# Gate and up projections of two SwiGLU layers as seven block products instead of eight, with the sums of weight blocks on GpSimd

**Trace summary.** How to read it: one execution, slowest core, us unless ns; L and a number is a source line. 1 busy time by engine, 2 the same in 40 slices (tenths; PEclk the granted TensorE clock), 3 DMA queues, 4 the chain that set the end, 5 groups by cost and what they waited for, 6 DMA issues and landing times.

```text
span 3323.4 us, 49297 instructions
## 1 busy us (share of the span) xinstructions
PE 3058.0 (92%) x19991; PEld 2866.3 (86%) x19991; DVE 1266.6 (38%) x1979; ACT 943.3 (28%) x1631; POOL 344.2 (10%) x342
## 2 busy tenths in 40 slices
PE   5999959999999999999888688988789999999999
PEld 5999938899999999998787567776379999999999
DVE  5112752443322323342031677775054332232232
ACT  4212414331101101231323576663042211111110
POOL 0000130000100101000000344442000100000010
PEclk9999969899999999999889699998789999999999
DMA  3110043011111111112410000002221111111113
GB/s 148 58 45 20 2 147 122 31 38 51 44 51 44 42 53 44 42 53 77 135 35 17 1 2 1 2 1 64 90 83 38 51 44 51 45 43 46 51 42 130
DMA packets 64341, 173.37 MB, mean 52 GB/s; under 512 B 7473, under 2 KB 28095, under 8 KB 63055
## 3 DMA queue, kind: packets, MB, share of 16 engines
q1 hardware_dynamic: 49512, 153.18, 13.7%
q10 hardware_dynamic: 14664, 17.90, 1.7%
HBM read 157.25 MB, written 17.99 MB: 53 GB/s over the span
## 4 chain that ended last, share of the span: by engine, by line
PE 70%; DVE 6%; issue 3%; DVEq 2%; ACT 2%; SPq 2%; DMA 1%; POOL 0%; POOLq 0%; ACTq 0%
PE ps L350 58%; PE ps L2397 1%; PE ps L1881 1%; PE ps L2354 1%; PE ps L2341 1%; PE ps L1455 1%; PE ps L2343 1%; DVE jf L2508 1%; SPq L1851 1%; SPq L1852 0%; DVEq L2263 0%; DMA kTw<-win_k 0%; PE ps L1422 0%; PE ps L2218 0%; PE ps L1448 0%
## 5 line engine op out<-in xcount | busy, mean ns | idle before, releaser
L350 PE MATMUL ps<-h_hi,w_hi 128*128 128x344 f32 x3360 | 725.3, 325 | 36.4 <-DVE h_lo L409 12.7
L350 PE MATMUL ps<-h_lo,w_hi 128*128 128x344 f32 x3360 | 718.8, 323 | 0.0
L350 PE MATMUL ps<-h_hi,w_lo 128*128 128x344 f32 x3360 | 714.4, 321 | 0.0
L350 PEld LDWEIGHTS ps<-h_hi,w_hi 128*128 128x128 f32 x3360 | 571.0, 190 | 43.5 <-issue 34.0
L350 PEld LDWEIGHTS ps<-h_lo,w_hi 128*128 128x128 f32 x3360 | 574.2, 191 | 0.0
L350 PEld LDWEIGHTS ps<-h_hi,w_lo 128*128 128x128 f32 x3360 | 564.8, 190 | 0.0
L300 DVE TENSOR_TENSOR w_lo<-w_raw,w_hi 128x1024 fp32r<-128x1024 f32 (+1 forms) x202 | 303.5, 1503 | 257.1 <-ACT w_hi L294 256.9
L294 ACT ACTIVATE w_hi<-w_raw 128x1024 fp32r<-128x1024 f32 (+1 forms) x202 | 208.3, 1032 | 492.6 <-PE ps L350 432.4
L1654 POOL TENSOR_TENSOR f_silu<-f_silu,nb_r 128x1032 f32<-128x1032 f32 x44 | 107.4, 2442 | 1740.8 <-ACT f_silu L1618 1740.8
L1577 DVE TENSOR_TENSOR xT<-xT,ps 128x1032 f32 (+1 forms) x64 | 78.7, 1229 | 448.9 <-PE ps L350 448.9
L350 PE MATMUL ps<-hid_hi,w_hi 128*128 128x344 f32 x1056 | 224.1, 321 | 0.0
(11 more groups left out here) (495 smaller groups left out, 3632.1 us busy)
## 6 DMA issues: line engine op xcount, KB each, us to landing
w_raw<-w_gu SPq DMA_DIRECT2D x88, 512.0 KB, 3.6
w_raw<-w_dn SPq DMA_DIRECT2D x32, 448.0 KB, 3.2
w_raw<-w_a SPq DMA_DIRECT2D x27, 512.0 KB, 3.7
xT<-xT SPq DMA_DIRECT2D x2, 4128.0 KB, 16.7
w_raw<-w_o SPq DMA_DIRECT2D x16, 512.0 KB, 3.7
w_raw<-w_dn SPq DMA_DIRECT2D x16, 512.0 KB, 3.6
pages<-cmp SPq DMA_DIRECT2D x64, 128.0 KB, 2.5
w_raw<-w_b SPq DMA_DIRECT2D x9, 512.0 KB, 3.7
```

The source lines that it names most:

```text
L350: mm = pe.matmul(ps[:, 3 * slot + c, 0:cut], w[:, slot, k * P:(k + 1) * P], a[:, k, c * cut:(c + 1) * cut], start=(k == 0 and w is w_hi an ...
```

**Starting point.**

- time, median of 3 runs (lowest to highest): 3328.36 us (3317.64 to 3331.23)
- span of the profiled execution: 3323.4 us
- TensorE matmul busy: 3058.0 us, 92% of the span, 19991 matmuls
- TensorE weight load busy: 2866.3 us, 86%, 19991
- VectorE busy: 1266.6 us, 38%
- ScalarE busy: 943.3 us, 28%
- GpSimd busy: 344.2 us, 10%
- mean granted clock of TensorE: 0.950 of full speed

**Task.**

```python
def rmsnorm(x, g):
    xf = x.astype(jnp.float32)
    y = xf * lax.rsqrt(jnp.mean(xf * xf, axis=-1, keepdims=True) + EPS)
    return (y * g.astype(jnp.float32)).astype(x.dtype)

def swiglu(h, w_gu, w_down):
    gu = h @ w_gu
    return (jax.nn.silu(gu[..., :D_FF]) * gu[..., D_FF:]) @ w_down

def run_trunk(x, q_pos0, mem_kv, init_states, build_ctx, prm):
    states = []
    ctx = None
    rows = None
    for l in range(DEPTH):
        h = rmsnorm(x, prm['g_mix'][l])
        if l < N_A_LAYERS:
            p = h @ prm['w_in_a'][l]
            mix, st = mlstm_mixer(p, init_states[l], prm['b_if'][l], prm['g_hnorm'][l])
            states.append(st)
        else:
            j = l - N_A_LAYERS
            p = h @ prm['w_in_b'][j]
            mix = nsa_mixer(p, q_pos0, ctx, prm['g_q'][j], prm['b_gate'][j], prm['rel_table'])
        mem_o = mem_attn(p[..., -MEM_W:], mem_kv[l], prm['g_mem_q'][l])
        x = x + jnp.concatenate([mix, mem_o], axis=-1) @ prm['w_out'][l]
        x = x + swiglu(rmsnorm(x, prm['g_ffn'][l]), prm['w_gu'][l], prm['w_down'][l])
        if l == N_A_LAYERS - 1:
            rows = kv_rows(x, prm['g_kv'], prm['w_kv'], prm['g_k_slc'], prm['g_k_win'])
            ctx = build_ctx(*rows)
    new_states = tuple(jnp.stack([st[i] for st in states]) for i in range(3))
    return x, new_states, rows
```

**Modification.** Two gate tiles (or two up tiles) now form one piece: 256 output features by 1024 contraction rows by 1032 tokens, cut in two along each axis. Instead of eight products of blocks (128 features, 512 rows, 516 tokens) the piece takes seven, by Winograd's form of Strassen's scheme. Each product is four contraction chunks times three high and low products times two matmuls of 258 tokens: 168 matmuls for a piece, where two tiles before took 144 of 344 tokens.

The four sums and differences of token blocks (`t1` to `t4`) are made once for each layer, on VectorE and GpSimd, around the end of the output projection and within the first piece. The four sums of weight blocks are made for each piece on GpSimd, from the raw weights. The seven weight blocks ("units", 128 x 512) go through a ring of three slots, each split into high and low by ScalarE and VectorE as before. The seven products go to three pairs of PSUM banks, with accumulation in place where the scheme adds products; ScalarE copies four results out of PSUM, and VectorE adds four others to the copies. Silu and the two scalings now work on both gate tiles at once in SBUF.

The order is also new: after each up piece and the next gate piece come the eight down tiles of one hidden pair (18 matmuls of 344 tokens each) and are added to `xT`; the last down piece takes two pairs. So `xT` is added to 80 times in a layer where it was 24 times. The number of down matmuls stays. A loop goes eight times over an up, a gate and a down piece. Host code lays the weights out in the order of use. The core of the diff, with helper classes, loads and the norm's part left out:

```diff
...
 FF = 2816
 FT = FF // P
-FCUT = [0, 8, 15, 22]
+HT = N // 2
+HC = N // 4
+FP = FT // 2
 EPS = 1e-6
...
-        hid_hi = place("hid_hi", [P, 8, N], F32R, at=arena)
-        hid_lo = place("hid_lo", [P, 8, N], F32R, at=arena + 32 * N)
-        f_silu = place("f_silu", [P, N], at=arena + 64 * N)
-        f_t = place("f_t", [P, N], at=arena + 68 * N)
-        assert arena + 72 * N <= arena_end
+        f_hid = place("f_hid", [P, 2, 2, N], F32R, at=arena + 48 * N)
+        f_hid_z = place("f_hid_z", [P, 2, 2, N], F32R, at=arena)
+        b11 = place("b11", [P, 2, 4, HT], F32R, at=arena)
+        t1 = place("t1", [P, 2, 4, HT], F32R, at=arena + 16 * N)
+        b21 = place("b21", [P, 2, 4, HT], F32R, at=arena + 32 * N)
+        h_start = x_end
+        b22 = place("b22", [P, 2, 4, HT], F32R, at=h_start)
+        t2 = place("t2", [P, 2, 4, HT], F32R, at=h_start + 16 * N)
+        t3 = place("t3", [P, 2, 4, HT], F32R, at=h_start + 32 * N)
+        t4 = place("t4", [P, 2, 4, HT], F32R, at=h_start + 48 * N)
+        tmp = place("tmp", [P, 8, HT], at=arena + 48 * N)
+        g_b = place("g_b", [P, 2, N], at=arena + 64 * N)
+        u_b = place("u_b", [P, 3, HT], at=arena + 76 * N)
+        assert arena + 76 * N + 12 * HT <= arena_end
+        s_ab = place("s_ab", [P, 2, 512], at=rows2_at)
...
+        XA, XB = (4, 0), (0, 4)
+        YB, ZB = 6, 2
+        def x_bank(b):
+            return (XA if b.kind == "g" else XB)[b.l]
+        def half(bank):
+            return ps[:, bank:bank + 2, 0:HC]
+        def two(ap):
+            return ap.rearrange("p (c t) -> p c t", c=2)
+        def triple(b, i):
+            bank = (XB if (i % 2 == 0) != (b.kind == "z") else XA)[b.l]
+            return 3 if bank else 0
+        quads = ((0, 0, 0), (0, 1, 2), (1, 1, 1), (1, 0, 0))
+        def gate_quad(i):
+            m, t, _ = quads[i]
+            return g_b[:, m, t * HT:(t + 1) * HT]
+        def up_quad(i):
+            return u_b[:, quads[i][2], :]
+        def hid_quad(b, i, which):
+            m, t, _ = quads[i]
+            return (f_hid_z if b.last else f_hid)[:, which, m, t * HT:(t + 1) * HT]
+        def unit_source(b, n):
+            if b.kind in "dz":
+                return f_raw[b.l][b.slot(n // 2)][:, 512 * (n % 2):512 * (n % 2) + 512]
+            if n in (2, 4):
+                return s_ab[:, 0, :]
+            if n in (3, 6):
+                return s_ab[:, 1, :]
+            return f_raw[b.l][b.slot(n // 5)][:, (0, 512, 0, 0, 0, 512)[n]:][:, 0:512]
+        def unit_hi(act, b, n):
+            if b is None:
+                return
+            if not (b.first and b.kind == "g" and n < 3):
+                act.wait_ge(f_pe, b.unit(n - 2))
+            if b.kind in "dz":
+                act.wait_ge(f_in[b.slot(n // 2)], b.landed(n // 2))
+            elif n in (2, 3, 4, 6):
+                act.wait_ge(f_sum, b.quad({2: 1, 3: 2, 4: 3, 6: 4}[n]))
+            else:
+                act.wait_ge(f_in[b.slot(n // 5)], b.landed(n // 5))
+            act.activation(f_ring[b.l][(b.u0 + n) % 3][:, 0, :], unit_source(b, n), ACT.Copy).then_inc(f_hi, 1)
+        def unit_lo(dve, b, n):
+            if b is None:
+                return
+            if not (b.first and b.kind == "g" and n < 3):
+                dve.wait_ge(f_pe, b.unit(n - 2))
+            dve.wait_ge(f_hi, b.unit(n + 1))
+            to = f_ring[b.l][(b.u0 + n) % 3]
+            dve.tensor_tensor(to[:, 1, :], unit_source(b, n), to[:, 0, :].bitcast(F32), ALU.subtract).then_inc(f_lo, 1)
...
+        def pair_act(act, b, nb, pb):
+            def copied(i, bank):
+                to = gate_quad(i) if b.kind == "g" else up_quad(i)
+                act.activation(two(to), half(bank), ACT.Copy).then_inc(e_a, 1)
+            for n in range(7):
+                if not (b.first and b.kind == "g" and n == 0):
+                    unit_hi(act, *ahead(b, nb, n + 2))
+                if n == 0 and pb:
+                    tail_act(act, pb)
+                if n == 2:
+                    act.wait_ge(f_pe, b.unit(2))
+                    if b.kind == "g":
+                        if b.first:
+                            act.wait_ge(n_add, 8 * (n_at[norm_of[b.l]] + 1))
+                        else:
+                            act.wait_ge(f_m, b.part(4, 0))
+                    elif not (b.first and b.l == 0):
+                        act.wait_ge(hid_ready, b.part(4, 0))
+                    copied(0, YB)
+                    if b.kind == "u":
+                        hid_hi(act, b, 0)
+                if n == 3:
+                    act.wait_ge(f_pe, b.unit(3))
+                    copied(2, ZB)
+                if n == 4:
+                    act.wait_ge(f_pe, b.unit(4))
+                    copied(1, x_bank(b))
+                if n == 5 and b.kind == "u":
+                    hid_hi(act, b, 1)
+                if n == 6:
+                    act.wait_ge(f_pe, b.unit(6))
+                    if b.kind == "u":
+                        act.wait_ge(hid_ready, b.part(4, 1))
+                    copied(3, YB)
+                    if b.kind == "g":
+                        silu(act, b, 0)
+                if b.first and b.kind == "g":
+                    entry_act(act, b.l, n)
+        def silu(act, b, m):
+            act.wait_ge(f_g, b.part(2, m + 1))
+            act.activation(g_b[:, m, :], g_b[:, m, :], ACT.Silu).then_inc(f_s, 1)
+        def hid_hi(act, b, i):
+            act.wait_ge(f_m, b.part(4, i + 1))
+            act.activation(hid_quad(b, i, 0), up_quad(i), ACT.Copy).then_inc(f_h, 1)
...
+        def entry_dve(dve, l, n):
+            g = f"g_ffn{l}"
+            if n == 1:
+                for i in range(4):
+                    dve.wait_ge(o_hi, 28 * l + (12, 14, 15, 16)[i])
+                    dve.tensor_tensor(t2[:, 1, i, :], tmp[:, 4 + i, :], t2[:, 0, i, :].bitcast(F32), ALU.subtract).then_inc(o_lo, 1)
+            if n == 2:
+                for i in range(4):
+                    dve.wait_ge(o_hi, 28 * l + 17 + i)
+                    dve.scalar_tensor_tensor(out=b22[:, 1, i, :], in0=xT[:, 4 + i, HT:], scalar=G(g, 4 + i),
+                                             in1=b22[:, 0, i, :].bitcast(F32), op0=ALU.mult, op1=ALU.subtract).then_inc(o_lo, 1)
+            if n == 3:
+                for i in range(4):
+                    dve.wait_ge(o_t3, 4 * l + i + 1)
+                    dve.scalar_tensor_tensor(out=tmp[:, 4 + i, :], in0=xT[:, 4 + i, 0:HT], scalar=G(g, 4 + i), in1=tmp[:, 4 + i, :],
+                                             op0=ALU.mult, op1=ALU.subtract).then_inc(o_c, 1)
+            if n == 4:
+                for i in range(4):
+                    dve.wait_ge(o_hi, 28 * l + 21 + i)
+                    dve.tensor_tensor(t4[:, 1, i, :], tmp[:, 4 + i, :], t4[:, 0, i, :].bitcast(F32), ALU.subtract).then_inc(o_lo, 1)
...
+        def added(dve, b, i, bank, ended, copies):
+            to = two(gate_quad(i) if b.kind == "g" else up_quad(i))
+            dve.wait_ge(f_pe, b.unit(ended))
+            dve.wait_ge(e_a, b.quad(copies))
+            dve.tensor_tensor(to, to, half(bank), ALU.add).then_inc(e_c, 1)
+        def gated(dve, b, i):
+            dve.wait_ge(f_r, b.part(2, 1 + (i > 1)))
+            dve.tensor_tensor(up_quad(i), up_quad(i), gate_quad(i), ALU.mult).then_inc(f_m, 1)
+        def hid_below(dve, b, i):
+            dve.wait_ge(f_h, b.part(4, i + 1))
+            dve.tensor_tensor(hid_quad(b, i, 1), up_quad(i), hid_quad(b, i, 0).bitcast(F32), ALU.subtract).then_inc(hid_ready, 1)
+        def pair_dve(dve, b, nb, pb):
+            for n in range(7):
+                if n == 0 and pb:
+                    ends_dve(dve, pb)
+                if n == 2:
+                    added(dve, b, 0, x_bank(b), 2, 1)
+                    if b.kind == "u":
+                        dve.drain()
+                        gated(dve, b, 0)
+                if n == 5:
+                    added(dve, b, 1, ZB, 5, 3)
+                    if b.kind == "u":
+                        dve.drain()
+                        gated(dve, b, 1)
+                if not (b.first and b.kind == "g" and n == 0):
+                    unit_lo(dve, *ahead(b, nb, n + 2))
+                if pb and pb.kind == "u" and n == 0:
+                    gated_ends(dve, pb)
+                if pb and pb.kind == "u" and n == 1:
+                    hid_ends(dve, pb)
+                if b.kind == "u" and n in (3, 6):
+                    hid_below(dve, b, n // 6)
+                if b.first and b.kind == "g":
+                    entry_dve(dve, b.l, n)
+        def ends_dve(dve, b):
+            if b.kind == "d":
+                down_added(dve, b, KC - 1)
+                return
+            added(dve, b, 2, x_bank(b), 7, 2)
+            added(dve, b, 3, x_bank(b), 7, 4)
+        def gated_ends(dve, b):
+            dve.drain()
+            gated(dve, b, 2)
+            gated(dve, b, 3)
+        def hid_ends(dve, b):
+            hid_below(dve, b, 2)
+            hid_below(dve, b, 3)
```

(206 more changed lines are left out.)

314 lines of the change are left out of this document (274 added, 40 removed).

**After the run.** New time over old: 0.9858, so faster.

The changed kernel takes 3279.01 us (median of 4 runs, 3274.1 to 3282.34) against 3326.45 us of the kernel before beside it: ratio 0.9858, 95% interval 0.984 to 0.9876. It is 47 us or 1.4% faster, where 78 to 80 us were forecast; the time lies inside the stated range of 3215 to 3300 us.

What follows compares the result with a forecast made beforehand. TensorE was taken as the limit in the feed-forward parts, so number and width of matmuls set the time: 3328 - 110 (matmul time) + 30 (new waits) = 3248 us, range 3215 to 3300; faster 0.85, same 0.06, slower 0.09.

Steps and rivals of the forecast that it cites:

- The matmul time: Gate and up projections of both layers: 6336 matmuls, 999 us, become 7392 of 258 columns, 888 us; 110 us less.
- some 14 ns: Gate and up matmuls: the part of each that does not shrink with its columns, making the saving 11% instead of 12.5%.
- The allowance for waits: Feed-forward parts: new waits of some 30 us in all, for the first pieces, the last pieces and the loop.
- 5 were allowed: Loop over up, gate and down pieces: about 5 us for stalls.
- a chain of about 2 us: Behind some products: ScalarE split and copy, 0.5 us each, VectorE add 0.6 us, with hand-offs; just fits 2.9 us.
- 8 were allowed: First piece of each layer, where token sums must be made in time: 8 us a layer.
- The allowance of 4 us: Last pieces of the feed-forward work: 4 us of waits.
- The rival of the prediction: Five dependent products in each of 44 pieces wait 0.6 us for hand-offs: 132 us, about 3350 us; slower had 0.09.
- The busy shares: Up, gate and down piece, 63 us of TensorE: VectorE about 33 us, GpSimd 20 us of work, neither full.

**Why the prediction was right, and where 31 us went.**

The forecast was 3248 us, from 110 us less matmul time and about 30 us of new waits; measured were 3279 us. The direction and the mechanism were right. That the time fell into the range owes something to its width: 3215 to 3300 us holds waits from nothing to 82 us. The prediction put 0.85 on faster; the gain is clear of noise, but at 1.4% it is a small one.

*The matmul time was right.* The step: 6336 matmuls of 344 columns at 157.6 ns become 7392 of 258 columns at 120.2 ns, so 110 us go. A gate or up piece without waits takes 168 matmuls in 20.33 us, 121.0 ns each, where two tiles took 22.7 us. In one run the order of work on ScalarE and VectorE was mended and the work behind the other waits (GpSimd's weight sums and the first pieces' token blocks) was cut to 8 columns; the output is then not the reference's, but the matmuls are the same in number and width. There the two feed-forward parts took 1399.9 us instead of the 1505.7 us of the kernel before, 105.8 us less. Seven products for eight would be 12.5% of the gate and up time; the share of a matmul that does not shrink with its columns brings it to about 10.4%. The prediction put that share at some 14 ns, which its own two widths do not give: 157.6 ns for 344 and 119.3 ns for 256 columns make 0.435 ns a column and 8 ns besides. Its sum goes by that slope, so nothing hangs on the 14 ns.

*The allowance for waits was the term that was mis-sized.* It said about 30 us; the feed-forward parts stood at 1459.1 us, 59 us above the 1399.9 us that the same matmuls take with those waits removed. So the scheme saved 106 us of matmul time and waits handed 59 us back, more than half; the 47 us that are left are the gain. That is the main cause of the measured outcome, and it has three parts.

1. In the loop: about 20 us, where 5 were allowed. The prediction reckoned a chain of about 2 us (a split, a copy out of PSUM, an add) against a product of 2.9 us and found that it just fits. The three steps measured 0.63, 0.59 and 0.69 us, 1.9 us without hand-offs where 1.6 us was reckoned, and in the up pieces of the loop the chain does fit. In each gate piece behind an up piece VectorE first had to split two hidden quarters of the up piece, and these took 2.39 us instead of 1.30 us since GpSimd made a weight sum beside them; so the add out of PSUM came late and the fourth of the seven products began 1.0 us late. Moved behind the read-out, the two splits cost nothing and the kernel took 3255.1 us. With the order kept but GpSimd's sums cut to 8 columns, gate pieces fell from 21.3 to 20.33 us as well. The error was to look at the chain and not at what stands ahead of it in an engine's queue, and to cost VectorE's work without GpSimd beside it.

2. The first gate and up piece of each layer: 32.4 and 27.2 us against 22.3 and 20.3 us in the run with the waits removed, 17 us a layer, where 8 were allowed. With the token blocks cut to 8 columns the first gate piece took 23.3 us, so their making is most of it; with the second silu moved behind the first copy the first up piece took 23 us instead of 27.2. What GpSimd's sums add to this is shown too (28.6 to 30.0 us and 22.4 to 24.2 us without them), but the shares overlap. About 5 us of the 17 are not waits but TensorE's clock. In each layer it stood at the lower of its two levels, 1.2 GHz, for 13.7 us in two stretches; in the first layer the first begins 2 us behind a wait of 3.2 us and the second inside a wait of 4.0 us. Some 52 matmuls follow one another there at about 0.21 us instead of 0.121 us, which makes the 5 us. In the run with the waits removed the whole part stands at 1.00. The prediction had no term for this.

3. The last pieces: an up piece 1.8 us too long, gone with the silu moved; and about 1.6 us in the last down piece, which nothing tried here removes (they are in the 1399.9 us too). That is 3.4 us a layer. The allowance of 4 us was right if it is meant for each layer, as the sum of some 30 us needs (16 + 8 + 5); taken once it was half of what came.

Windows over most of the first gate and up piece of the first layer, kernel after, and then over its two stretches at the lower clock (the last columns are the granted clock of TensorE, the DMA share and GB/s):

```profile
724.00:770.00 46.00, 35.90 (x243) 33.55 (x242) 33.99 (x34) 27.18 (x42) 30.02 (x16) 0.89 0.13 40
770.00:781.50 11.50, 11.50 (x85) 11.50 (x84) 6.96 (x9) 3.51 (x6) 2.92 (x3) 0.86 0.15 51
746.00:752.70 6.70, 6.23 (x28) 5.64 (x27) 5.39 (x5) 2.14 (x3) 6.48 (x5) 0.50 0.02 6
766.50:773.20 6.70, 6.08 (x28) 6.11 (x29) 6.38 (x5) 2.18 (x5) 5.13 (x3) 0.50 0.27 81
```

*The rival of the prediction,* hand-offs longer than a product at five places in each of 44 pieces and 3350 us, had the right kind of loss and the wrong extent: one place in 20 of the 44 pieces, beside the first and last ones. *The busy shares were right.* VectorE was reckoned at 33 us and GpSimd at 20 us for an up, a gate and a down piece of 63 us; the windows show 36.3 and 21.8 us. No engine but TensorE was full, and TensorE still waited.

Both orders mended together (VectorE's two splits behind the read-out, the second silu behind the first copy; the work and the output stay) gave 3245.4 us, ratio 0.9751 (0.9734 to 0.9767) to the kernel before.

**What to carry to other kernels.**

A scheme that saves matmuls shortens the time between two signals as well as the sum: here from 11.3 us for a tile to 2.9 us for a product, so every engine's queue has to be read in order for what stands ahead of the instruction that TensorE waits for. Put the read-out of PSUM ahead of all work that is due only a piece later, and let no engine stand at a wait for a slow chain with urgent work queued behind it. When work goes to GpSimd, estimate VectorE's operations with both operands in SBUF as if the two took turns: of two that overlap, add the rest of the first to the second.

**What the runs showed of the hardware that was not expected.**

VectorE and GpSimd lengthen each other. One split of a hidden quarter (two operands in SBUF, 128x516) takes from 0.68 to 1.79 us in the kernel after and never over 0.70 us where GpSimd's sums are cut to 8 columns; here are the two groups, min/median/max in ns, first of the kernel after, then of that run:

```profile
L1964 DVE TENSOR_TENSOR f_hid<-u_b,f_hid x80: 680/691/1789, 771.2 to 3190.4; 128x516 fp32r<-128x516 f32 x80
...
L2015 DVE TENSOR_TENSOR xT<-xT,ps x160: 1214/1229/1231, 806.0 to 3273.9; 128x1032 f32<-128x1032 f32 x160
```

```profile
L1964 DVE TENSOR_TENSOR f_hid<-u_b,f_hid x80: 685/689/697, 768.2 to 3152.0; 128x516 fp32r<-128x516 f32 x80
```

An addition that reads one operand from PSUM (L2015) never took over 1.23 us, though 70 of the 160 ran beside GpSimd. GpSimd pays too, and which of the two pays goes by which started first. At 852.66 us of the kernel after, the sum of GpSimd started 0.16 us into a split of VectorE and took 1.68 us, where the 18 sums of the same line that ran with nothing of VectorE beside them took 1.29 us; at 848.22 us another sum started first and took 1.28 us, and the two products of VectorE that started 0.09 us later took 2.36 us instead of the 1.30 us with the sums cut. Through the whole trace the 52 of GpSimd's 176 weight sums that began while VectorE was at work with two operands in SBUF took 1.45 us or more, the other 124 at most 1.30 us. The trace before had the sign already: the split `w_lo` took 1.22 us in the median and 2.63 us at most, and it had two kinds: the 44 of 202 that ran beside GpSimd's scaling of 2.4 us took at least 2.52 us, the others at most 1.23 us. The group of that tile:

```profile
L300 DVE TENSOR_TENSOR w_lo<-w_raw,w_hi x202: 1030/1220/2629, 15.0 to 3300.5; 128x1024 fp32r<-128x1024 f32 x85, 128x896 fp32r<-128x896 f32 x16
```

The mean of 1503 ns on the page of the kernel before was a mixture of the two. The Trainium skill, page "SBUF — State Buffer", section "Who interferes with whom", says that a VectorE instruction with two SBUF inputs contends with a GpSimd instruction that reads SBUF, and that one with at most one SBUF input outside the two-port modes does not. The traces agree with both: 1.79 against 0.70 us, and 1.231 us at most for L2015.
